# First feed-forward product: one 512-column matmul for both activation halves

## The chip, the cores and the metric

The kernel runs on one core of one Trainium2 chip. The metric is the device time of one execution in microseconds; three runs of the kernel before gave 367.62, 367.96 and 368.09 us. A profiled execution took 368.44 us, of which 366.5 us lie between its first and its last instruction (the span).

## What is computed

One layer of a decoder trunk over 256 tokens of width 1024, in float32:

```
h = rmsnorm(x, g_mix);  proj = h @ w_in            # q, k, v, u, two gates
o = causal attention(q, k, v), 8 heads of 64
cz = silu(layernorm(depthwise conv of 31 taps over a * sigmoid(g)))
x = x + (gate_a * (o @ w_attn_up) + gate_c * (cz @ w_conv_pw + b)) @ w_out
h = rmsnorm(x, g_ffn)
x = x + square(relu(h @ w_ff1)) @ w_ff2            # w_ff1 1024 x 4096, w_ff2 4096 x 1024
return rmsnorm(x, g_final)
```

The change touches `square(relu(h @ w_ff1))`.

## The kernel before

Every large product is made from two parts of each operand. A weight tile `raw` is cast to `w_hi`, and `w_lo = raw - w_hi`; an activation is split in the same way. A product is then the sum of three matmuls on TensorE: high weight times low activation (the cross term), high times high, and low weight times high activation. `b_hi` and `b_lo` hold the two parts of the transposed activation h, each as 128 partitions x 8 chunks of K x 256 tokens.

Weights come in units of 1 MB: SyncE (SP) loads `raw[slot]` (4 slots) as soon as VectorE has made the `w_lo` of the unit that used the slot before; ScalarE casts `w_hi` once TensorE is done with that slot (`used`); VectorE subtracts. TensorE waits for both (`hi_made`, `lo_made`).

The feed-forward part has 8 blocks of 512 hidden columns. `up` (line 995) makes one half of K of the first product: for each of 4 column groups c of 128 hidden columns, which have one PSUM bank each (banks 4 to 7), and for each of 4 chunks k it issues three 256-column matmuls, lines 1001, 1002 and 1003, into the first 256 columns of the bank. Two units (j = 0 and 1) make a block, 96 matmuls. The weights are the stationary side here. Two further units (j = 2 and 3) multiply the hidden values of a block with w_ff2: 24 matmuls of 512 columns each, in `products`, lines 801, 802 and 805, into banks 0 to 3, which collect all 8 blocks.

Block 0 of the first product comes ahead of the loop (line 1010). Then four matmuls with a zero operand (line 1016) open the accumulation of banks 0 to 3, so that all products can add to them. The loop of 7 turns (line 1018) makes in turn i the first product of block i + 1 (j = 0, 1) and then the second product of block i (j = 2, 3). The second product of block 7 follows the loop.

Between the two products stands this chain for each block. ScalarE (`relu_out`, line 508) takes the relu of two PSUM banks at a time into `hid`: the first pair when TensorE has done c = 1 of the second unit (`ff1_half`), the second when the unit is done. VectorE squares `hid` into `hid_sq` (`hidden_square`, lines 737 and 749). In the next turn, after the second products of the turn before, ScalarE casts `hid_sq` to `a_hi` (`hidden_high`, line 519) and VectorE makes `a_lo` (`hidden_low`, line 743). TensorE waits for `relu_made` ahead of j = 0 (line 1025), since the banks have to be read before they are written again, and for `f_lo` ahead of j = 2 (line 1029).

Each engine runs its instructions in the order in which they are written. In a turn VectorE has: `w_lo` and `hidden_low` (j = 0), `w_lo` and `hidden_square` (j = 1), `w_lo` (j = 2), `w_lo` (j = 3). ScalarE has the casts and `hidden_high`, `relu_out` at the same places. GpSimd does nothing in this part.

Of the kernel before, what the change touches and what calls it, by code (L numbers as in the profile page):

```python
# [6 lines left out]
P = 128  # L7
T = 256
TT = T // P
D = 1024  # L10
KD = D // P
# [7 lines left out]
HK = 4  # L19
# [17 lines left out]
FB = F // W  # L37
U_LOOP = U_FF + 2
# [23 lines left out]
F32R = mybir.dt.float32r  # L62
BF16 = mybir.dt.bfloat16
ALU = mybir.AluOpType
ACT = mybir.ActivationFunctionType
# [19 lines left out]
def build(nc, x, g_mix, w_in, b_glu, w_dw, b_dw, ln_g, ln_b, w_conv_pw, b_conv_pw,  # L85
# [35 lines left out]
    with ExitStack() as ctx:  # L121
        def sb(name, shape, dt=F32):
            return ctx.enter_context(nc.sbuf_tensor(name, shape, dt))

        def sem(name):
            return ctx.enter_context(nc.semaphore(name))
# [3 lines left out]
        w_hi = sb("w_hi", [P, SLOTS, HK, W], F32R)  # L130
        w_lo = sb("w_lo", [P, SLOTS, HK, W], F32R)


        a_hi = sb("a_hi", [P, KD, T], F32R)
        a_lo = sb("a_lo", [P, KD, T], F32R)
        b_hi = sb("b_hi", [P, KD, T], F32R)
        b_lo = sb("b_lo", [P, KD, T], F32R)
        res = sb("res", [P, TT, D])
        nat = sb("nat", [P, TT, D])
        gates = sb("gates", [P, 2, TT, D])  # L140
# [18 lines left out]
        zero_b = sb("zero_b", [P, W], BF16)  # L159
# [17 lines left out]
        hid = nat[:, 0, :].rearrange("p (c t) -> p c t", c=4)  # L177
        hid_sq = nat[:, 1, :].rearrange("p (c t) -> p c t", c=4)
        silu_x = zn[:, :, :].rearrange("p t c -> p (t c)").rearrange("p (c t) -> p c t", c=CC)

        ps = ctx.enter_context(nc.psum_tensor("ps", [P, 8, W], F32))
        TB, SB0 = 4, 6
# [78 lines left out]
        h_tr = sem("h_tr")  # L261
        h_hi = sem("h_hi")
        h_lo = sem("h_lo")
        relu_made = sem("relu_made")
        ff1_half = sem("ff1_half")
        square_made = sem("square_made")
        rsq_made = sem("rsq_made")
        f_hi = sem("f_hi")
        f_lo = sem("f_lo")
# [106 lines left out]
        def _(act):  # L376
# [71 lines left out]
            for n in range(U_LOOP):  # L448
# [32 lines left out]
                if n == S_SILU:  # L481
# [4 lines left out]
                    for half in range(2):  # L486
                        act.wait_ge(silu_made, half + 1)
                        pair = slice(2 * half, 2 * half + 2)
                        nc.scalar.copy(b_hi[:, CC + 2 * half:CC + 2 * half + 2], silu_x[:, pair]).then_inc(cz_hi, 1)
                if n in (U_CONV + 1, U_OUT):  # L490
                    col, bank = n - U_CONV - 1, (TB, SB0)[n - U_CONV - 1]
# [3 lines left out]
                if n in (U_OUT + 3, U_FF):  # L495
                    half = 0 if n == U_OUT + 3 else 1
                    act.wait_ge(h_tr, half + 1)
                    for c in range(4):
                        k = 4 * half + c
# [5 lines left out]
                        nc.scalar.activation(nat[:, t], res[:, t], ACT.Square,  # L505
                                             accum_out=sq_sum[:, 1, t:t + 1]).then_inc(sq_made, 1)

            def relu_out(blocks, units):

                for half in range(2):  # L510
                    if half == 0:
                        act.wait_ge(ff1_half, blocks)
                    else:
                        act.wait_ge(used, units)
                    pair = slice(2 * half, 2 * half + 2)
                    nc.scalar.activation(hid[:, pair], ps[:, TB + 2 * half:TB + 2 * half + 2, 0:T],  # L516
                                         ACT.Relu).then_inc(relu_made, 1)

            def hidden_high(dst, blocks):

# [1 line left out]
                nc.scalar.copy(dst[:, 0:4], hid_sq).then_inc(f_hi, 1)  # L522

            act.wait_ge(sq_made, 2 * TT)
            relu_out(1, U_LOOP)
            with act.Fori(0, FB - 1) as i:
                for j in range(4):
                    slot = (j + AHEAD_LOOP) % SLOTS

                    act.wait_ge(raw_full[slot], i * 16 + raw_count(U_LOOP + j + AHEAD_LOOP))  # L530
                    act.wait_ge(used, i * 4 + (U_LOOP + j + AHEAD_LOOP - SLOTS + 1))
                    nc.scalar.copy(w_hi[:, slot], raw[:, slot]).then_inc(hi_made, 1)  # L532
                    if j == 0:
                        act.wait_ge(used, i * 4 + U_LOOP)
                        hidden_high(a_hi, i + 1)
                    if j == 1:
                        act.wait_ge(square_made, i + 1)
                        relu_out(i + 2, i * 4 + (U_LOOP + 2))
            hidden_high(b_hi, FB)

            for t in range(TT):
# [12 lines left out]
        def _(dve):  # L554
# [12 lines left out]
            for pair in range(4):  # L567
                dve.wait_ge(xt_hi, 2 * pair + 2)
                for k in (2 * pair, 2 * pair + 1):
                    nc.vector.scalar_tensor_tensor(out=a_lo[:, k], in0=x_chunk(k), scalar=gmix[:, k:k + 1],  # L570
                                                   in1=a_hi[:, k].bitcast(F32), op0=ALU.mult,
                                                   op1=ALU.subtract).then_inc(xt_lo, 1)
# [13 lines left out]
            def conv_products(step):  # L586

                for m in conv_share(step):
                    tap, c = CONV[m]
                    if tap == 0:  # L590
                        nc.vector.tensor_scalar(conv[:, c], z[:, c, 0:T], dw[:, c:c + 1], vec[:, V_BDW + c:V_BDW + c + 1],
                                                ALU.mult, ALU.add).then_inc(conv_step, 1)
                    else:
                        dve.wait_ge(conv_step, conv_before(m) + 1)
                        w = tap * CC + c
                        nc.vector.scalar_tensor_tensor(out=conv[:, c], in0=z[:, c, tap:tap + T], scalar=dw[:, w:w + 1],  # L596
                                                       in1=conv[:, c], op0=ALU.mult, op1=ALU.add).then_inc(conv_step, 1)
# [33 lines left out]
            for n in range(U_LOOP):  # L631
                if n in GLU_AT:

                    dve.wait_ge(vec_made, 2)
                    for c in (2 * GLU_AT[n], 2 * GLU_AT[n] + 1):
                        dve.wait_ge(glu_sig, c + 1)
                        nc.vector.scalar_tensor_tensor(out=z[:, c, PAD:PAD + T], in0=ps[:, TB + c, 0:T],
                                                       scalar=vec[:, V_BGLU + c:V_BGLU + c + 1], in1=conv[:, c],
                                                       op0=ALU.add, op1=ALU.mult).then_inc(z_made, 1)
# [73 lines left out]
                if n in (U_OUT + 3, U_FF):  # L713
                    half = 0 if n == U_OUT + 3 else 1
# [18 lines left out]
                if n + AHEAD < U_LOOP + AHEAD_LOOP:  # L733
                    low(n + AHEAD)
                conv_products(n)

            def hidden_square(blocks):

                dve.wait_ge(relu_made, blocks * 2)
                dve.wait_ge(f_lo, blocks - 1)  # L740
                nc.vector.tensor_tensor(hid_sq, hid, hid, ALU.mult).then_inc(square_made, 1)  # L741

            def hidden_low(hi, lo, blocks):

                dve.wait_ge(f_hi, blocks)
                nc.vector.tensor_tensor(lo[:, 0:4], hid_sq, hi[:, 0:4].bitcast(F32), ALU.subtract).then_inc(f_lo, 1)

            dve.wait_ge(relu_made, 2)
            nc.vector.tensor_tensor(hid_sq, hid, hid, ALU.mult).then_inc(square_made, 1)
            with dve.Fori(0, FB - 1) as i:  # L750
                for j in range(4):
                    slot = (j + AHEAD_LOOP) % SLOTS
                    dve.wait_ge(hi_made, i * 4 + (U_LOOP + j + AHEAD_LOOP + 1))
                    nc.vector.tensor_tensor(w_lo[:, slot], raw[:, slot], w_hi[:, slot].bitcast(F32),  # L754
                                            ALU.subtract).then_inc(lo_made, 1)
                    if j == 0:
                        hidden_low(a_hi, a_lo, i + 1)
                    if j == 1:
                        hidden_square(i + 2)
            hidden_low(b_hi, b_lo, FB)  # L760
            dve.wait_ge(rsq_made, 1)
# [24 lines left out]
        def _(pe):  # L786
# [10 lines left out]
            def products(slot, k, hi, lo, bank, t, start, stop, low_sem=None):  # L797

                dst = ps[:, bank]
                tok = slice(t * P, t * P + P)  # L800
                nc.tensor.matmul(dst, lo[:, tok], w_hi[:, slot, k], start=start, stop=False)  # L801
                nc.tensor.matmul(dst, hi[:, tok], w_hi[:, slot, k], start=False, stop=False)  # L802
                if low_sem is not None:
                    pe.wait_ge(low_sem, 1)
                return nc.tensor.matmul(dst, hi[:, tok], w_lo[:, slot, k], start=False, stop=stop)  # L805
# [186 lines left out]
                          (lambda: res_transposed(0)) if half == 1 and col == 1 else None),  # L992
                         place=1 if half == 1 else HK - 1, tiles=True)

            def up(slot, j, between=None, place=0):

                for c in range(4):
                    cols = slice(c * P, c * P + P)
                    for k in range(HK):
                        dst, kk = ps[:, TB + c, 0:T], HK * j + k  # L1000
                        nc.tensor.matmul(dst, w_hi[:, slot, k, cols], b_lo[:, kk], start=kk == 0, stop=False)  # L1001
                        nc.tensor.matmul(dst, w_hi[:, slot, k, cols], b_hi[:, kk], start=False, stop=False)  # L1002
                        last = nc.tensor.matmul(dst, w_lo[:, slot, k, cols], b_hi[:, kk], start=False, stop=kk == KD - 1)  # L1003
                    if j == 1 and c == 1:
                        last.then_inc(ff1_half, 1)
                    if c == place and between is not None:
                        between()
                last.then_inc(used, 1)
# [3 lines left out]
                weights(U_FF + half)  # L1012
                up((U_FF + half) % SLOTS, half, (lambda: res_transposed(1)) if half == 0 else None)

            for bank in range(4):
                nc.tensor.matmul(ps[:, bank], zero_b[:, 0:P], zero_b[:], start=True, stop=False)

            with pe.Fori(0, FB - 1) as i:
                for j in range(4):

                    pe.wait_ge(hi_made, i * 4 + (U_LOOP + j + 1))
                    pe.wait_ge(lo_made, i * 4 + (U_LOOP + j + 1))
                    if j < 2:
                        if j == 0:
                            pe.wait_ge(relu_made, i * 2 + 2)
                        up(j, j)
                        continue
                    if j == 2:
                        pe.wait_ge(f_lo, i + 1)
                    for t in range(TT):  # L1030
                        for k in range(HK):
                            last = products(j, k, a_hi[:, k], a_lo[:, k], 2 * t + j - 2, t, False, False)
                    last.then_inc(used, 1)

            weights(U_LAST + 1)
            pe.wait_ge(f_lo, FB)
# [32 lines left out]
```

## Time and profile before

| what | value |
|---|---|
| median of 3 runs | 367.96 us (367.62 to 368.09) |
| profiled execution | 368.44 us |
| its span | 366.5 us |
| mean granted TensorE clock over the span | 0.99 |
| TensorE matmul busy | 355.6 us, 97% of the span |
| VectorE busy | 245.8 us, 67% |
| ScalarE busy | 174.9 us, 48% |
| GpSimd busy | 9.2 us, 3% |

PE is TensorE's matmul, PEld its weight load, DVE VectorE, ACT ScalarE, POOL GpSimd, SP SyncE; L1001 is line 1001 of the kernel. A matmul's duration in the profile covers its whole way through the array, and consecutive ones overlap; how fast a stream of them goes is read from the distance between their starts. `ps` is the PSUM tensor, `nat` holds `hid` and `hid_sq`.

### The profile page before, as it was taken

The numbers are of one execution on the slowest core, as the hardware profiler recorded it, in microseconds if no ns is written. First come the engines' busy times: TensorE is split into PE (matmuls) and PEld (weight loads), VectorE is DVE, ScalarE is ACT, GpSimd is POOL, SyncE is SP. The second block draws the span as 40 slices with busy tenths as digits, with TensorE's granted clock in tenths as the row PEclk, the third lists the DMA queues.
The fourth block names the chain that finished last, engine by engine and source line by source line (L and its number), as shares of the span: only waits on it lengthen the run. The fifth ranks groups of instructions, "written<-read, shape, count | busy, mean of one in ns | idle before, by whom it ended". The sixth has DMA issues, their size and how long they took to land.

```text
span 366.5 us, 5099 instructions
## 1 busy us (share of the span) xinstructions
PE 355.6 (97%) x2019; PEld 306.7 (84%) x2020; DVE 245.8 (67%) x298; ACT 174.9 (48%) x195; POOL 9.2 (3%) x18
## 2 busy tenths in 40 slices
PE   6999999999999999999999999999999999999993
PEld 3778888777788888888999899898998989989882
DVE  1779999898899779983837561736626375362734
ACT  3694454564493555353635643436344263541513
POOL 3000000000021000000000000000000000000000
PEclk9899999999999999999999999999999999999998
DMA  8998465533334563756364493671837628360003
GB/s 274 348 341 309 120 224 156 190 116 114 116 114 119 196 236 104 257 190 219 116 220 127 128 324 121 201 256 32 313 114 220 238 73 274 111 229 0 0 0 114
DMA packets 33993, 63.71 MB, mean 174 GB/s; under 512 B 1178, under 2 KB 5434, under 8 KB 33980
## 3 DMA queue, kind: packets, MB, share of 16 engines
q1 hardware_dynamic: 33676, 63.01, 51.7%
q10 hardware_dynamic: 304, 0.53, 0.4%
q8 instruction: 9, 0.15, 0.2%
q14 instruction: 4, 0.03, 0.0%
HBM read 62.48 MB, written 1.05 MB: 173 GB/s over the span
## 4 chain that ended last, share of the span: by engine, by line
PE 90%; DVE 5%; issue 2%; DMA 2%; ACT 0%; SPq 0%; POOLq 0%; POOL 0%
PE ps L805 20%; PE ps L801 20%; PE ps L802 19%; PE ps L1001 8%; PE ps L1002 8%; PE ps L1003 8%; PE ps L788 3%; DVE conv L596 2%; DMA raw<-in_w_in_dram 2%; DVE w_lo L558 1%; PE ps L863 1%; PE ps L893 1%; PE ps L866 1%; DVE smax L602 0%; DVE w_lo L575 0%
## 5 line engine op out<-in xcount | busy, mean ns | idle before, releaser
L801 PE MATMUL ps<-w_hi,a_lo 128*128 128x512 f32 x288 | 114.3, 397 | 2.5 <-DVE a_lo L570 2.5
L805 PE MATMUL ps<-w_lo,a_hi 128*128 128x512 f32 x288 | 113.0, 392 | 0.3 <-DVE w_lo L575 0.3
L802 PE MATMUL ps<-w_hi,a_hi 128*128 128x512 f32 x288 | 112.8, 392 | 0.0
L1001 PE MATMUL ps<-b_lo,w_hi 128*128 128x256 f32 x256 | 72.6, 284 | 0.0
L1002 PE MATMUL ps<-b_hi,w_hi 128*128 128x256 f32 x256 | 72.4, 283 | 0.0
L1003 PE MATMUL ps<-b_hi,w_lo 128*128 128x256 f32 x256 | 72.4, 283 | 0.0
L385 ACT CAST w_hi<-raw 128x2048 fp32r<-128x2048 f32 (+1 forms) x30 | 56.4, 1884 | 30.8 <-PE ps L805 26.5
L754 DVE TENSOR_TENSOR w_lo<-raw,w_hi 128x2048 fp32r<-128x2048 f32 x28 | 63.5, 2290 | 11.1 <-ACT w_hi L532 11.1
L558 DVE TENSOR_TENSOR w_lo<-raw,w_hi 128x2048 fp32r<-128x2048 f32 x29 | 66.0, 2282 | 5.1 <-ACT w_hi L385 5.0
L801 PEld LDWEIGHTS ps<-w_hi,a_lo 128*128 128x128 f32 x288 | 54.6, 190 | 13.3 <-DVE w_hi L564 2.7
L805 PEld LDWEIGHTS ps<-w_lo,a_hi 128*128 128x128 f32 x288 | 54.4, 189 | 12.3 <-DVE w_lo L575 0.8
L802 PEld LDWEIGHTS ps<-w_hi,a_hi 128*128 128x128 f32 x288 | 54.6, 190 | 10.6
L532 ACT CAST w_hi<-raw 128x2048 fp32r<-128x2048 f32 x28 | 52.7, 1910 | 7.5 <-PE ps L805 7.5
L596 DVE SCALAR_TENSOR_TENSOR conv<-z,dw,conv 128x256 f32<-128x256 f32 x120 | 50.7, 492 | 0.0
L1001 PEld LDWEIGHTS ps<-b_lo,w_hi 128*128 128x128 f32 x256 | 49.1, 192 | 0.6 <-ACT nat L516 0.3
L1002 PEld LDWEIGHTS ps<-b_hi,w_hi 128*128 128x128 f32 x256 | 49.1, 192 | 0.3
L1003 PEld LDWEIGHTS ps<-b_hi,w_lo 128*128 128x128 f32 x256 | 49.1, 192 | 0.0
L741 DVE TENSOR_TENSOR nat<-nat 128x1024 f32<-128x1024 f32 x7 | 8.6, 1225 | 46.4 <-ACT nat L516 46.4
L516 ACT ACTIVATE nat<-ps 128x512 f32<-128x512 f32 x16 | 9.6, 598 | 60.4 <-PE ps L1003 60.4
L801 PE MATMUL ps<-w_hi,b_lo 128*128 128x512 f32 x48 | 18.9, 393 | 0.0
L805 PE MATMUL ps<-w_lo,b_hi 128*128 128x512 f32 x48 | 18.7, 390 | 0.0
L802 PE MATMUL ps<-w_hi,b_hi 128*128 128x512 f32 x48 | 18.7, 389 | 0.0
(113 smaller groups left out, 227.1 us busy)
## 6 DMA issues: line engine op xcount, KB each, us to landing
raw<-in_w_ff_dram SPq DMA_DIRECT2D x32, 1024.0 KB, 5.5
raw<-in_w_in_dram SPq DMA_DIRECT2D x14, 1024.0 KB, 5.2
raw<-in_w_out_dram SPq DMA_DIRECT2D x4, 1024.0 KB, 5.1
raw<-in_w_in_dram SPq DMA_DIRECT2D x6, 512.0 KB, 7.8
raw<-in_w_attn_up_dram SPq DMA_DIRECT2D x2, 1024.0 KB, 5.0
raw<-in_w_conv_pw_dram SPq DMA_DIRECT2D x2, 1024.0 KB, 5.0
res<-in_x_dram SPq DMA_DIRECT2D x2, 512.0 KB, 3.8
raw<-in_w_in_dram SPq DMA_DIRECT2D x4, 256.0 KB, 5.6
```

The costliest lines, as they stand in the source:

```text
L385: nc.scalar.copy(w_hi[:, n % SLOTS, part], raw[:, n % SLOTS, part]).then_inc(hi_made, 1)
L532: nc.scalar.copy(w_hi[:, slot], raw[:, slot]).then_inc(hi_made, 1)
L558: nc.vector.tensor_tensor(w_lo[:, n % SLOTS], raw[:, n % SLOTS], w_hi[:, n % SLOTS].bitcast(F32), ALU.subtract).then_inc(lo_made, 1)
L596: nc.vector.scalar_tensor_tensor(out=conv[:, c], in0=z[:, c, tap:tap + T], scalar=dw[:, w:w + 1], in1=conv[:, c], op0=ALU.mult, op1=ALU.ad ...
L754: nc.vector.tensor_tensor(w_lo[:, slot], raw[:, slot], w_hi[:, slot].bitcast(F32), ALU.subtract).then_inc(lo_made, 1)
L788: return nc.tensor.transpose(dst, src, ident[0:src.shape[0], 0:src.shape[0]])
L801: nc.tensor.matmul(dst, lo[:, tok], w_hi[:, slot, k], start=start, stop=False)
L802: nc.tensor.matmul(dst, hi[:, tok], w_hi[:, slot, k], start=False, stop=False)
L805: return nc.tensor.matmul(dst, hi[:, tok], w_lo[:, slot, k], start=False, stop=stop)
L1001: nc.tensor.matmul(dst, w_hi[:, slot, k, cols], b_lo[:, kk], start=kk == 0, stop=False)
L1002: nc.tensor.matmul(dst, w_hi[:, slot, k, cols], b_hi[:, kk], start=False, stop=False)
L1003: last = nc.tensor.matmul(dst, w_lo[:, slot, k, cols], b_hi[:, kk], start=False, stop=kk == KD - 1)
```

## The change

`b_hi` and `b_lo` become the two halves of one tile `b_both`, chunk by chunk, so that 512 neighbouring columns hold the high and the low part of a chunk. `up` issues two matmuls where it issued three: `w_hi` times both halves into all 512 columns of the bank, and `w_lo` times the high half into the first 256. The cross term is therefore left in columns 256 to 511. ScalarE copies these to `hid` (in place of the relu), VectorE adds the first 256 columns to them (`hidden_sum`, two instructions a block), and the square becomes max(hid, 0) * hid in one instruction. TensorE's wait for `relu_made` ahead of j = 0 becomes two waits for `sum_made`, ahead of c = 0 and of c = 2. The zero matmuls go: the turn for i = 0 stands outside the loop, and its first second-product matmul of each bank starts the accumulation. The loop then runs from 1.

```diff
-        b_hi = sb("b_hi", [P, KD, T], F32R)
-        b_lo = sb("b_lo", [P, KD, T], F32R)
+        b_both = sb("b_both", [P, KD, 2, T], F32R)
+        b_hi, b_lo = b_both[:, :, 0], b_both[:, :, 1]
...
-            def relu_out(blocks, units):
+            def cross_out(blocks, units):
...
-                    nc.scalar.activation(hid[:, pair], ps[:, TB + 2 * half:TB + 2 * half + 2, 0:T],
-                                         ACT.Relu).then_inc(relu_made, 1)
+                    nc.scalar.copy(hid[:, 2 * half:2 * half + 2],
+                                   ps[:, TB + 2 * half:TB + 2 * half + 2, T:2 * T]).then_inc(cross_made, 1)
...
+            def hidden_sum(crosses):
+                for half in range(2):
+                    pair = slice(2 * half, 2 * half + 2)
+                    dve.wait_ge(cross_made, crosses + (half + 1))
+                    nc.vector.tensor_tensor(hid[:, pair], ps[:, TB + 2 * half:TB + 2 * half + 2, 0:T], hid[:, pair],
+                                            ALU.add).then_inc(sum_made, 1)
...
             def hidden_square(blocks):
-                dve.wait_ge(relu_made, blocks * 2)
-                dve.wait_ge(f_lo, blocks - 1)
-                nc.vector.tensor_tensor(hid_sq, hid, hid, ALU.mult).then_inc(square_made, 1)
+                dve.wait_ge(sum_made, blocks * 2)
+                nc.vector.scalar_tensor_tensor(out=hid_sq, in0=hid, scalar=0.0, in1=hid, op0=ALU.max,
+                                               op1=ALU.mult).then_inc(square_made, 1)
...
                     if j == 1:
+                        hidden_sum(i * 2 + 2)
+                        dve.wait_ge(f_lo, i + 1)
                         hidden_square(i + 2)
...
-            def up(slot, j, between=None, place=0):
+            def up(slot, j, between=None, place=0, sums=None):
...
+                    if sums is not None and c % 2 == 0:
+                        pe.wait_ge(sum_made, sums + (c // 2 + 1))
                     for k in range(HK):
-                        dst, kk = ps[:, TB + c, 0:T], HK * j + k
-                        nc.tensor.matmul(dst, w_hi[:, slot, k, cols], b_lo[:, kk], start=kk == 0, stop=False)
-                        nc.tensor.matmul(dst, w_hi[:, slot, k, cols], b_hi[:, kk], start=False, stop=False)
-                        last = nc.tensor.matmul(dst, w_lo[:, slot, k, cols], b_hi[:, kk], start=False, stop=kk == KD - 1)
+                        kk = HK * j + k
+                        nc.tensor.matmul(ps[:, TB + c], w_hi[:, slot, k, cols], b_both[:, kk].rearrange("p a t -> p (a t)"),
+                                         start=kk == 0, stop=False)
+                        last = nc.tensor.matmul(ps[:, TB + c, 0:T], w_lo[:, slot, k, cols], b_hi[:, kk],
+                                                start=False, stop=kk == KD - 1)
...
-            for bank in range(4):
-                nc.tensor.matmul(ps[:, bank], zero_b[:, 0:P], zero_b[:], start=True, stop=False)
-
-            with pe.Fori(0, FB - 1) as i:
+            def hidden_block(i, first):
                 for j in range(4):
...
                     if j < 2:
-                        if j == 0:
-                            pe.wait_ge(relu_made, i * 2 + 2)
-                        up(j, j)
+                        up(j, j, sums=i * 2 if j == 0 else None)
                         continue
...
-                            last = products(j, k, a_hi[:, k], a_lo[:, k], 2 * t + j - 2, t, False, False)
+                            last = products(j, k, a_hi[:, k], a_lo[:, k], 2 * t + j - 2, t, first and k == 0, False)
                     last.then_inc(used, 1)
+
+            hidden_block(0, True)
+            with pe.Fori(1, FB - 1) as i:
+                hidden_block(i, False)
```

## Rows read from the trace of the kernel before

**Rows 1.** Page, part 1: busy time of each engine, share of the span, instructions.

```profile
PE 355.6 (97%) x2019; PEld 306.7 (84%) x2020; DVE 245.8 (67%) x298; ACT 174.9 (48%) x195; POOL 9.2 (3%) x18
```

**Rows 2.** Page, part 4: the chain that ended last, share of the span by engine.

```profile
PE 90%; DVE 5%; issue 2%; DMA 2%; ACT 0%; SPq 0%; POOLq 0%; POOL 0%
```

**Rows 3.** Windows, one turn: PE, PEld, DVE, ACT, POOL busy, PEclk, DMA share, GB/s.

```profile
237.30:248.80 11.50, 11.50 (x97) 11.47 (x96) 3.52 (x2) 3.45 (x3) 0.00 (x0) 1.00 0.72 235
248.80:259.70 10.90, 10.90 (x50) 9.04 (x49) 8.01 (x4) 6.12 (x4) 0.00 (x0) 1.00 0.43 136
```

**Rows 4.** Timeline of TensorE over the same turn: start us, duration us, instruction.

```profile
237.33 0.28 PE L1001 MATMUL ps<-b_lo,w_hi 128*128 128x256 f32 x1
237.44 0.28 PE L1002 MATMUL ps<-b_hi,w_hi 128*128 128x256 f32 x1
...
248.72 0.28 PE L1003 MATMUL ps<-b_hi,w_lo 128*128 128x256 f32 x1
248.84 0.40 PE L801 MATMUL ps<-w_hi,a_lo 128*128 128x512 f32 x1
249.07 0.40 PE L802 MATMUL ps<-w_hi,a_hi 128*128 128x512 f32 x1
...
250.23 0.39 PE L801 MATMUL ps<-w_hi,a_lo 128*128 128x512 f32 x1
...
259.75 0.28 PE L1001 MATMUL ps<-b_lo,w_hi 128*128 128x256 f32 x1
```

**Rows 5.** Timeline ahead of the loop, TensorE, its weight load and ScalarE.

```profile
188.93 0.60 ACT L516 ACTIVATE nat<-ps 128x512 f32<-128x512 f32 x1 [3.60 <-PE ps L1003]
...
191.43 0.28 PE L1003 MATMUL ps<-b_hi,w_lo 128*128 128x256 f32 x1
191.78 0.81 PE L1016 MATMUL ps<-zero_b 128*128 128x512 bf16 x3
192.39 0.38 PE L1001 MATMUL ps<-b_lo,w_hi 128*128 128x256 f32 x1
192.62 0.28 PE L1002 MATMUL ps<-b_hi,w_hi 128*128 128x256 f32 x1
...
192.39 0.19 PEld L1001 LDWEIGHTS ps<-b_lo,w_hi 128*128 128x128 f32 x1 [0.30 <-ACT nat L516]
...
191.74 0.60 ACT L516 ACTIVATE nat<-ps 128x512 f32<-128x512 f32 x1 [2.22 <-PE ps L1003]
```

**Rows 6.** Timeline, the chain between the products: a turn, then the last block.

```profile
223.74 0.60 ACT L516 ACTIVATE nat<-ps 128x512 f32<-128x512 f32 x1 [5.70 <-PE ps L1003]
226.62 0.60 ACT L516 ACTIVATE nat<-ps 128x512 f32<-128x512 f32 x1 [2.28 <-PE ps L1003]
...
227.25 1.23 DVE L741 TENSOR_TENSOR nat<-nat 128x1024 f32<-128x1024 f32 x1 [6.89 <-ACT nat L516]
229.05 4.49 DVE L754 TENSOR_TENSOR w_lo<-raw,w_hi 128x2048 fp32r<-128x2048 f32 x2 [0.58 <-ACT w_hi L532]
...
345.56 1.22 DVE L746 TENSOR_TENSOR b_lo<-nat,b_hi 128x1024 fp32r<-128x1024 f32 x1
...
349.43 0.39 PE L801 MATMUL ps<-w_hi,b_lo 128*128 128x512 f32 x1
```

**Rows 7.** Lines by form: busy us, mean ns of one, idle before and its releasers.

```profile
L801 PE MATMUL ps<-w_hi,a_lo 128*128 128x512 f32 x288 | 114.3, 397 | 2.5 <-DVE a_lo L570 2.5
L532 ACT CAST w_hi<-raw 128x2048 fp32r<-128x2048 f32 x28 | 52.7, 1910 | 7.5 <-PE ps L805 7.5
L516 ACT ACTIVATE nat<-ps 128x512 f32<-128x512 f32 x16 | 9.6, 598 | 60.4 <-PE ps L1003 60.4
L741 DVE TENSOR_TENSOR nat<-nat 128x1024 f32<-128x1024 f32 x7 | 8.6, 1225 | 46.4 <-ACT nat L516 46.4
L768 DVE SCALAR_TENSOR_TENSOR res<-ps,rsq,res 128x512 f32<-128x512 f32 x4 | 3.0, 748 | 7.6 <-PE ps L805 7.6
L727 DVE TENSOR_TENSOR res<-ps,res 128x512 f32<-128x512 f32 x4 | 2.8, 689 | 6.9 <-PE ps L805 6.9
```

More of the change, by code:

```diff
@@ L263, in build @@
         h_lo = sem("h_lo")
-        relu_made = sem("relu_made")
+        cross_made = sem("cross_made")
+        sum_made = sem("sum_made")
         ff1_half = sem("ff1_half")
@@ L514, in relu_out @@
                         act.wait_ge(used, units)
-                    pair = slice(2 * half, 2 * half + 2)
-                    nc.scalar.activation(hid[:, pair], ps[:, TB + 2 * half:TB + 2 * half + 2, 0:T],
-                                         ACT.Relu).then_inc(relu_made, 1)
+                    nc.scalar.copy(hid[:, 2 * half:2 * half + 2],
+                                   ps[:, TB + 2 * half:TB + 2 * half + 2, T:2 * T]).then_inc(cross_made, 1)
             def hidden_high(dst, blocks):
@@ L524, in _ @@
             act.wait_ge(sq_made, 2 * TT)
-            relu_out(1, U_LOOP)
+            cross_out(1, U_LOOP)
             with act.Fori(0, FB - 1) as i:
@@ L537, in _ @@
                         act.wait_ge(square_made, i + 1)
-                        relu_out(i + 2, i * 4 + (U_LOOP + 2))
+                        cross_out(i + 2, i * 4 + (U_LOOP + 2))
             hidden_high(b_hi, FB)
@@ L746, in hidden_low @@
                 nc.vector.tensor_tensor(lo[:, 0:4], hid_sq, hi[:, 0:4].bitcast(F32), ALU.subtract).then_inc(f_lo, 1)
-            dve.wait_ge(relu_made, 2)
-            nc.vector.tensor_tensor(hid_sq, hid, hid, ALU.mult).then_inc(square_made, 1)
+            hidden_sum(0)
+            hidden_square(1)
             with dve.Fori(0, FB - 1) as i:
```

## The prediction

> **What bounds the kernel now.** I read four views, from coarse to fine. The busy shares come first: TensorE's matmuls cover 97% of the span, VectorE 67%, ScalarE 48% [rows 1]. A busy share alone does not prove a bound, so the chain that ended last comes next: 90% of it is TensorE [rows 2]. The stage the change works in is the feed-forward loop, so I then cut one turn of it into its two halves by windows. In the first product (237.30 to 248.80) and in the second (248.80 to 259.70) the matmuls fill the whole window, the granted clock is 1.00, the upper of the two levels (2.4 GHz), while VectorE works 3.52 of 11.50 us and 8.01 of 10.90 us, and the DMA share is 0.72 and 0.43 [rows 3]. Nothing but TensorE has a full window. The waits by line agree: ScalarE's casts in the loop waited only for TensorE to free a slot (7.5 us), never for a weight to arrive, and the matmul line L801 waited 2.5 us in the whole kernel, for `a_lo` of line 570 at the very start [rows 7]. So in this stage the end is set by how fast TensorE issues matmuls, and a step is worth what it takes from, or adds to, the distance between their starts.
>
> These distances need the timeline, since a single duration (0.28 or 0.40 us) overlaps with its neighbours. From 237.44 to 248.84 there are 95 starts of 256-column matmuls: 11.40 / 95 = 120.0 ns each. From 250.23 to 259.75 there are 42 starts of 512-column ones: 9.52 / 42 = 226.7 ns each [rows 4]. Twice the columns cost 1.89 times as much. A straight line through the two gives 0.417 ns a column (one column a cycle at 2.4 GHz) and a fixed 13.3 ns a matmul.
>
> **The change, part by part.**
>
> *Three matmuls become two.* The columns stay: 3 x 256 before, 512 + 256 after. What goes is one fixed price per group. Before, a group costs 3 x 120.0 = 360.0 ns; after, 226.7 + 120.0 = 346.7 ns; saved 13.3 ns. There are 8 blocks x 2 units x 4 column groups x 4 chunks = 256 groups, so 256 x 13.3 ns = 3.40 us. All of it is on the path, since TensorE waits for nothing here.
>
> The trace of before has no stream in which the two widths alternate, so this price needs bounds, and the seams between the stages are the nearest rows. A 256-column matmul that follows a 512-column one took 0.11 us to the next start (237.33 to 237.44); the first six 512-column ones behind a run of 256-column ones took (250.23 - 248.84) / 6 = 231.7 ns, the first 0.23 us [rows 4]. Best case 226.7 + 110 = 336.7 ns, saved 23.3 x 256 = 5.96 us. Worst case 231.7 + 120.0 = 351.7 ns, saved 8.3 x 256 = 2.12 us. Both seam effects at once give 231.7 + 110 = 341.7. I take 346.7: the two steady prices come from long runs, and the two seam effects pull against each other.
>
> Here a page speaks against the change. The Trainium skill (TensorE: Matmul & The Clock Gate, section Back-to-back issue gap) gives the distance of matmuls at the high clock as N/2.4 ns plus about 2.5 ns. By that a removed matmul frees 2.5 ns, the 256 of them an estimated 0.64 us in place of 3.40. The rows here disagree with its fixed term by both widths (120.0 against 109.2, 226.7 against 215.8), so I let the rows decide.
>
> *The zero matmuls and the wait behind them go.* Between the last matmul of block 0 (start 191.43, so its successor was due at 191.55) and the second of the loop (192.62, so a first one in step would have started at 192.50) lie 0.95 us: four zero matmuls, three of which the trace shows, and 0.30 us in which the weight load waited for the second relu [rows 5]. After the change the turn for i = 0 follows at once if the sums are there. The first copy starts when c = 1 of the last unit is done. That is 8 groups x 346.7 ns = 2.8 us ahead of the unit's end, and copy plus sum take 0.60 + 0.69 us [rows 7]. So c = 0 does not wait. The second copy starts about 0.2 us after the unit's end (191.43 + 0.12 = 191.55, copy at 191.74 [rows 5]); copy and sum end about 1.5 us after it, and TensorE reaches c = 2 only 2.8 us after it. Saved: 0.95 us. If something holds c = 0 after all, the 0.30 us stay or grow, and the least is nothing saved. It would fall below nothing only if the first sum ended over 0.95 us after the unit does. The start flags on the first products add no instruction.
>
> *ScalarE: copy for relu.* The same 128x512 out of two banks; I take the relu's 598 ns [rows 7]. The instructions beside it stay. It is hidden either way: in the loop TensorE does the second products, 10.9 us [rows 3], before it needs the banks again.
>
> *VectorE: two sums a block, and the square in another form.* A sum is a 128x512 add with one operand in PSUM, as line 727: 689 ns. The new square is a 128x1024 operation with max and multiply; the trace has no such row of this size, so its bounds are the old square, 1225 ns, and twice the 128x512 operation of the same form, 2 x 748 = 1496 ns [rows 7]; I take 1.28 us, nearer to the first, for the second counts a start twice. The first sum fits in the idle 6.89 us ahead of the old square. On the chain come 0.69 us for the second sum and 0.05 (at most 0.27) us for the square, so in the turn shown the square ends at about 227.25 + 0.69 + 1.28 = 229.2 us, where the next `w_lo` starts at 229.05 [rows 6]. That and what stands behind it in VectorE's order (two more `w_lo`, then `hidden_low`) start at most 0.4 us later: 0.69 + 0.27 us, less the 0.57 us that VectorE stood idle between 228.48 and 229.05. TensorE needs the first of these `w_lo` 10.9 us after the unit's end. The tightest place is the tail: `b_lo` was ready at 345.56 + 1.22 = 346.78 us, and TensorE used it at 349.43 [rows 6], 2.65 us of cover. Price of this part on the path: 0. If the cover were gone, it would cost up to 0.74 us once at the tail.
>
> *Waits, layout, loop.* The two waits for `sum_made` have the cover worked out above. The wait for `f_lo` between sum and square is for VectorE's own work earlier in the same turn. `b_hi` in pieces of 256 columns leaves all sizes as they are; cost 0. One turn outside the loop repeats its instructions; a turn's seam showed no gap (259.75 follows in step [rows 4]), so 0. SP's loads follow `lo_made`, and 4 MB a turn come in 22 us now and must in 22.4 - 32 x 0.0133 = 22.0 us; the DMA share has room [rows 3].
>
> **Sum.** 3.40 + 0.95 = 4.35 us. The profiled execution took 368.44 us, 366.5 of span and 1.94 around it; after the change 364.1, span 362.15. The median is 0.48 us below the profiled execution, so the forecast is 367.96 - 4.35 = 363.6 us.
>
> **The rivals.**
>
> *The wide pass behind a narrow one stays dear.* Every 512-column matmul now follows a 256-column one, as at the seam: 351.7 ns a group, 2.12 + 0.95 = 3.07 us, 364.9 us. For it: six in a row were slow at each seam. Against: they recover while the stream goes on, and the narrow one behind a wide one was early.
>
> *The seams' gain without their loss.* 336.7 ns a group: 5.96 + 0.95 = 6.9 us, 361.1 us. For it the 0.11 us row; against it, that the next row is back at 0.12.
>
> *The removed matmul frees hardly anything.* If nearly all of the fixed 13.3 ns stayed in the group, because it hangs on the columns and operands and not on the number of matmuls, only the 0.95 us and a fraction remain: about 366.5 us. Against: 120.0 and 226.7 ns differ by the columns alone. The Trainium skill's 2.5 ns (the page above) would come out here, at an estimated 366.4.
>
> *Slower: the new sum holds TensorE in each turn.* VectorE works in order, and the sums stand behind the `w_lo` of j = 1 and behind ScalarE's copy. If the second sum ended more than 10.9 + 2.8 = 13.7 us after the unit, TensorE would stand ahead of c = 2 in each of 7 turns. The gain is used up at 4.35 / 7 = 0.62 us of waiting a turn; with 1 us the time is 367.96 - 4.35 + 7 = 370.6 us. For it: one more step between TensorE and its banks, on an engine with 67% of busy time. Against: the sum should end 1.5 us after the unit, 12 us ahead of need.
>
> **How the numbers follow.** Forecast 0.80 (own range 362.9 to 364.6, which takes in a junction that saves nothing); dear wide pass 0.08; double gain 0.05; hardly anything 0.03; slower 0.04. The range 362.3 to 365.2 holds the forecast, the dear pass and a part of the double gain. A measurement of this kernel can tell 0.2%, 0.74 us, from no change. Forecast, dear pass and double gain are faster, and most of the fourth case; that gives 0.94 faster, 0.02 the same, 0.04 slower.
>
> **What would show it.** In the profile after: in `up`, starts of wide and narrow matmuls 346 to 347 ns a pair, 11.1 us for a block against 11.5. No L1016, and the first matmul of turn 0 in step with block 0. VectorE's sums within 2 us of the unit's end, TensorE's idle time before `up` at 0. I am wrong if pairs stay near 360 ns, or if TensorE waits for a sum.

## The result, and the profile after

The changed kernel takes 365.89 us (median of 6 runs, 365.24 to 366.68) against 368.20 us (367.62 to 368.57) for the kernel before in the same session: ratio 0.9935, 95% interval 0.9923 to 0.9948. It is faster by 2.3 us, where 4.35 was forecast; the direction was right, the size was about half (0.53), and the time lies above the range of the prediction. The profiled execution took 366.68 us, its span 364.7.

The busy shares hardly moved: TensorE still has 97%, and the chain that ended last is still its own. Page of the changed kernel, parts 1 and 4:

```profile
PE 353.4 (97%) x1760; PEld 292.7 (80%) x1760; DVE 256.2 (70%) x314; ACT 174.8 (48%) x195; POOL 9.2 (3%) x18
...
PE 89%; DVE 5%; issue 2%; DMA 2%; ACT 0%; SPq 0%; POOLq 0%; POOL 0%
```

The two halves of a turn by windows (busy of PE, PEld, DVE, ACT, POOL, then the clock, DMA share, GB/s), which answer to [rows 3]:

```profile
214.26:225.55 11.29, 11.29 (x66) 9.79 (x64) 4.21 (x3) 3.45 (x3) 0.00 (x0) 1.00 0.71 239
225.55:236.49 10.94, 10.94 (x50) 9.01 (x49) 8.62 (x5) 6.12 (x4) 0.00 (x0) 1.00 0.42 137
```

A turn takes 22.23 us in place of 22.42, and the matmuls fill it as before at the same clock. The first product takes 11.29 us, where 32 x 346.7 ns = 11.09 were forecast. The lines by form show no idle time ahead of the wide passes (below, the 512-column matmuls are the wide passes and the 256-column ones the narrow passes, and one of each is a pair):

```profile
L1013 PE MATMUL ps<-b_both,w_hi 128*128 128x512 f32 x256 | 90.8, 399 | 0.0
```

So TensorE waits for nobody; its passes themselves are further apart than I had put them. The timeline of TensorE in that turn shows where (start us, duration us):

```profile
214.60 0.40 PE L1013 MATMUL ps<-b_both,w_hi 128*128 128x512 f32 x1
214.83 0.28 PE L1015 MATMUL ps<-b_both,w_lo 128*128 128x256 f32 x1
214.95 0.40 PE L1013 MATMUL ps<-b_both,w_hi 128*128 128x512 f32 x1
215.19 0.28 PE L1015 MATMUL ps<-b_both,w_lo 128*128 128x256 f32 x1
215.31 0.40 PE L1013 MATMUL ps<-b_both,w_hi 128*128 128x512 f32 x1
...
215.66 0.40 PE L1013 MATMUL ps<-b_both,w_hi 128*128 128x512 f32 x1
...
225.20 0.40 PE L1013 MATMUL ps<-b_both,w_hi 128*128 128x512 f32 x1
```

From 214.60 to 225.20 there are 30 pairs: 10.60 / 30 = 353.3 ns each. Three pairs in a row take 0.35, 0.36 and 0.35 us, and then it repeats. The two steady prices of [rows 4] add up to 346.7 ns. Over these 30 pairs the records of the trace give a wide pass 236.0 ns up to the next start (226.7 steady) and a narrow one 117.3 (120.0 steady): the wide pass costs 9.3 ns more than in a run, and the narrow one gives back only 2.7.

The other terms came out as forecast. At the first turn no zero matmul and no wait are left, and the pairs go on in step across the end of block 0:

```profile
191.65 0.40 PE L1013 MATMUL ps<-b_both,w_hi 128*128 128x512 f32 x1
...
192.01 0.40 PE L1013 MATMUL ps<-b_both,w_hi 128*128 128x512 f32 x1
...
192.36 0.40 PE L1013 MATMUL ps<-b_both,w_hi 128*128 128x512 f32 x1
```

Lines by form on VectorE and ScalarE, which answer to [rows 7]:

```profile
L741 DVE TENSOR_TENSOR nat<-ps,nat 128x512 f32<-128x512 f32 x16 | 11.1, 692 | 42.5 <-ACT nat L516 42.5
L748 DVE SCALAR_TENSOR_TENSOR nat<-nat 128x1024 f32<-128x1024 f32 x8 | 9.8, 1225 | 0.3
L516 ACT COPY nat<-ps 128x512 f32<-128x512 f32 x16 | 9.4, 588 | 57.5 <-PE ps L1015 57.5
```

A sum takes 692 ns (689 forecast), the new square 1225 (1280 forecast; the old one took 1225 too), the copy 588 (598). In the turn shown the second sum ends at 226.37 + 0.69 = 227.06 us, while TensorE needs it at c = 2 of the next turn, 2.8 us behind 236.49: 12 us of cover, as forecast. Timeline of VectorE:

```profile
226.37 0.69 DVE L741 TENSOR_TENSOR nat<-ps,nat 128x512 f32<-128x512 f32 x1 [2.12 <-ACT nat L516]
```

To add up the stage free of what comes ahead of it, I use the distance from the first matmul of `up` to the first second-product matmul of block 7. Before it is 349.43 [rows 6] less 179.18, after it is 347.66 less 179.84; timelines of TensorE, the kernel before first, the changed one second:

```profile
179.18 0.28 PE L1001 MATMUL ps<-b_lo,w_hi 128*128 128x256 f32 x1
```

```profile
179.84 0.39 PE L1013 MATMUL ps<-b_both,w_hi 128*128 128x512 f32 x1
...
347.66 0.39 PE L811 MATMUL ps<-w_hi,b_both 128*128 128x512 f32 x1
```

That is 170.25 and 167.82 us: 2.43 us saved. The span shows 1.8 only, since this execution entered the stage 0.66 us later: ahead of it stands code that is the same in both kernels, and the kernel's very first product waited 3.0 us for its activations (2.5 before).

### The profile page after: what moved, and what is told of

The parts are those of the page before. It is cut to its first block, busy times and chain, and to the rows that moved or that the text cites. A ratio compares the mean times of both kernels' runs of the same rounds, so it can differ in the third digit from the quotient of the medians.

```text
span 364.7 us, 4601 instructions
## 1 busy us (share of the span) xinstructions
PE 353.4 (97%) x1760; PEld 292.7 (80%) x1760; DVE 256.2 (70%) x314; ACT 174.8 (48%) x195; POOL 9.2 (3%) x18
## 4 chain that ended last, share of the span: by engine, by line
PE 89%; DVE 5%; issue 2%; DMA 2%; ACT 0%; SPq 0%; POOLq 0%; POOL 0%
PE ps L815 20%; PE ps L811 20%; PE ps L812 20%; PE ps L1013 16%; PE ps L1015 8%; PE ps L798 3%; DVE conv L596 2%; DMA raw<-in_w_in_dram 2%; DVE w_lo L558 1%; PE ps L873 1%; PE ps L903 1%; PE ps L876 1%; DVE smax L602 0%; DVE w_lo L575 0%; PE ps L987 0%
## 5 line engine op out<-in xcount | busy, mean ns | idle before, releaser
L1013 PE MATMUL ps<-b_both,w_hi 128*128 128x512 f32 x256 | 90.8, 399 | 0.0
L1015 PE MATMUL ps<-b_both,w_lo 128*128 128x256 f32 x256 | 71.9, 281 | 0.0
L1013 PEld LDWEIGHTS ps<-b_both,w_hi 128*128 128x128 f32 x256 | 48.1, 188 | 11.9
L1015 PEld LDWEIGHTS ps<-b_both,w_lo 128*128 128x128 f32 x256 | 48.3, 189 | 0.3
L741 DVE TENSOR_TENSOR nat<-ps,nat 128x512 f32<-128x512 f32 x16 | 11.1, 692 | 42.5 <-ACT nat L516 42.5
L516 ACT COPY nat<-ps 128x512 f32<-128x512 f32 x16 | 9.4, 588 | 57.5 <-PE ps L1015 57.5
L811 PE MATMUL ps<-w_hi,b_both 128*128 128x512 f32 x48 | 18.9, 393 | 0.0
L815 PE MATMUL ps<-w_lo,b_both 128*128 128x512 f32 x48 | 18.7, 390 | 0.0
L812 PE MATMUL ps<-w_hi,b_both 128*128 128x512 f32 x48 | 18.7, 389 | 0.0
L754 DVE TENSOR_TENSOR a_lo<-nat,a_hi 128x1024 fp32r<-128x1024 f32 x7 | 8.6, 1223 | 14.1 <-ACT a_hi L522 14.1
L522 ACT CAST a_hi<-nat 128x1024 fp32r<-128x1024 f32 x7 | 7.4, 1052 | 21.8 <-PE ps L815 21.6
```

The source lines that it names most:

```text
L741: nc.vector.tensor_tensor(hid[:, pair], ps[:, TB + 2 * half:TB + 2 * half + 2, 0:T], hid[:, pair], ALU.add).then_inc(sum_made, 1)
L1013: nc.tensor.matmul(ps[:, TB + c], w_hi[:, slot, k, cols], b_both[:, kk].rearrange("p a t -> p (a t)"), start=kk == 0, stop=False)
L1015: last = nc.tensor.matmul(ps[:, TB + c, 0:T], w_lo[:, slot, k, cols], b_hi[:, kk], start=False, stop=kk == KD - 1)
```

## The experiments

Theory A: a change of width between two passes costs, so that wide and narrow in turn are dearer than in runs. Rivals: B, the wide pass over `b_both` is dear in itself; C, two stationary blocks in turn cost, whatever the widths; D, the narrow pass waits for the columns that the wide one is writing in the same bank. And the second half of the account: is the first turn outside the loop worth its 0.95 us?

### Both parts alone

`x1_three_narrow` keeps all but the wide pass:

```diff
-nc.tensor.matmul(ps[:, TB + c], w_hi[...], b_both[:, kk].rearrange("p a t -> p (a t)"), start=kk == 0, stop=False)
+nc.tensor.matmul(ps[:, TB + c, T:2 * T], w_hi[...], b_lo[:, kk], start=kk == 0, stop=False)
+nc.tensor.matmul(ps[:, TB + c, 0:T], w_hi[...], b_hi[:, kk], start=False, stop=False)
```

> The new order (sums on VectorE, first turn outside the loop, no zero matmuls), but each group again with three 256-column matmuls: high weights times low half into columns 256 to 511, high times high and low times high into columns 0 to 255. This keeps all of the change but the wide pass. If the first group outside the loop is worth its 0.95 us and the sums on VectorE cost nothing, all theories expect 360 ns a group again and a time 0.95 us below the kernel before (ratio 0.9974), so about 1.5 us above the changed kernel. If the sums held TensorE, it would be above the kernel before.

Measured: 367.23 us against 368.08 before, ratio 0.9978 (0.9969 to 0.9987). By the distance above the stage takes 169.32 us (179.43 to 348.75), 0.93 us less than before. The first turn outside the loop, without zero matmuls, is worth its forecast, and the two sums a block cost nothing that the stage shows.

`x2_zeros_kept` undoes the other part:

```diff
-hidden_block(0, True)
-with pe.Fori(1, FB - 1) as i:
+for bank in range(4):
+    nc.tensor.matmul(ps[:, bank], zero_b[:, 0:P], zero_b[:], start=True, stop=False)
+with pe.Fori(0, FB - 1) as i:
```

> The changed kernel with the four zero matmuls put back and the loop running from 0 again; only the wide pass and the sums are left of the change. Expected: 0.9 us above the changed kernel, that is 1.5 us below the kernel before (ratio 0.996). Were the missing gain a loss at the loop (peeled turn, instruction supply), this kernel would lose nothing against the changed one, or win.

Measured: 366.53 us, ratio 0.9959 (0.9945 to 0.9972); the stage takes 168.47 us, 0.65 more than in the changed kernel. That is less than 0.9, and the timeline shows why: behind the zero matmuls the pairs of the first turn are faster.

```profile
191.09 1.04 PE L1044 MATMUL ps<-zero_b 128*128 128x512 bf16 x4
191.78 0.58 PE L1013 MATMUL ps<-b_both,w_hi 128*128 128x512 f32 x1
192.20 0.28 PE L1015 MATMUL ps<-b_both,w_lo 128*128 128x256 f32 x1
192.31 0.39 PE L1013 MATMUL ps<-b_both,w_hi 128*128 128x512 f32 x1
...
193.70 0.39 PE L1013 MATMUL ps<-b_both,w_hi 128*128 128x512 f32 x1
```

From 192.31 to 193.70 four pairs take 1.39 us, 347 ns each, the very price that was forecast, and it holds to the end of that block; a wide pass has 230 ns there and a narrow one 117, so lateness and gain cancel. The later turns of the same execution are back at 353.3. So the alternating stream has two steady prices, and I call what goes with them the fast and the slow pattern. This came out of a run that was made for something else, and the last two experiments go after it.

### Runs of one width

`x3_all_wide` makes every pass wide; `x4_grouped` keeps the passes and orders them in runs (its edit in short form; `wide` and `narrow` are the two matmuls of a group):

```diff
# x3_all_wide
-last = nc.tensor.matmul(ps[:, TB + c, 0:T], w_lo[...], b_hi[:, kk], ...)
+last = nc.tensor.matmul(ps[:, TB + c], w_lo[...], b_both[:, kk].rearrange("p a t -> p (a t)"), ...)
# x4_grouped
-for c in range(4): for k in range(HK): wide(c, k); narrow(c, k)
+for c in range(4): for k in range(HK): wide(c, k)
+for c in range(4): for k in range(HK): narrow(c, k)
```

> The narrow pass of each group is made wide as well: low weights times both halves, 512 columns (this adds the low times low term, so 256 columns more a group). Theory A, a pass is dear because its width differs from the one before it: no difference is left, each pass takes 226.7 ns, 453.3 ns a group, and the time is 256 x 100 ns = 25.6 us above the changed kernel, 391.5 us. Theory B, the wide pass is dear in itself here (over b_both, with w_hi as the stationary side): about 236 ns a pass, 472 ns a group, 30.4 us above, 396 us.

Measured: 391.11 us in one run, and the starts of two neighbours as theory A has it. Timeline of TensorE:

```profile
195.17 0.39 PE L1015 MATMUL ps<-b_both,w_lo 128*128 128x512 f32 x1
195.40 0.39 PE L1013 MATMUL ps<-b_both,w_hi 128*128 128x512 f32 x1
...
203.11 0.39 PE L1013 MATMUL ps<-b_both,w_hi 128*128 128x512 f32 x1
```

From 195.40 to 203.11 there are 34 passes at 226.8 ns. Neither `b_both`, nor the two stationary blocks in turn, nor writing the same bank twice costs anything at equal widths; B falls, and C and D with it as far as equal widths can tell.

> The same matmuls as in the changed kernel, in another order: in each unit first the 16 wide passes, then the 16 narrow ones. Theory A (alternation): a seam costs what it cost in the kernel before (the first five wide passes behind narrow ones 27 ns together, the first narrow one 7 ns early), so a unit takes 16 x 346.7 + 20 = 5.57 us in place of 16 x 353.3 = 5.65: 16 units save 1.4 us, 364.5 us (ratio to the kernel before 0.990). Theory B (the wide pass is dear in itself): 353.3 ns a pair as before, the time of the changed kernel.

Measured: 365.27 us (365.15 to 365.40), ratio 0.9924 (0.9910 to 0.9937). The turns do what theory A says, 22.01 us, but the total stays 0.8 us above the expectation. One line of the timeline names the loss: at the first turn TensorE now waits for the first sum, since its column groups become whole only 8 narrow passes ahead of the block's end. That start was due at 189.31 + 16 x 0.12 = 191.23 us and came at 191.98, 0.75 us late.

```profile
189.31 2.07 PE L1021 MATMUL ps<-b_both,w_lo 128*128 128x256 f32 x16
191.98 0.47 PE L1013 MATMUL ps<-b_both,w_hi 128*128 128x512 f32 x1 [0.59 <-DVE nat L741]
```

`x5_grouped_mirrored` mends that, by the narrow passes first in the second unit:

```diff
-for wide in (True, False):
+for wide in ((True, False) if j == 0 else (False, True)):
```

> As x4_grouped, but the second unit of a block makes its 16 narrow passes first and its 16 wide ones last. The narrow runs of both units then meet, a block has one seam from narrow to wide in place of two, the second products follow wide passes, and the first sum of block 0 is asked for 1.8 us ahead of the block's end in place of 1.0, so that the 0.75 us for which x4_grouped stood at the first turn go. Theory A (alternation): a turn takes 32 x 346.7 + 48 x 226.7 + about 20 ns = 21.99 us against 22.24 in the changed kernel; with 8 blocks 1.9 us below the changed kernel, 364.0 us, ratio to the kernel before 0.989. If it is not below 365.0, seams are not what is missing.

Measured: 364.05 us (363.85 to 364.58) against 368.12 before, ratio 0.9883 (0.9857 to 0.9908): the fastest kernel here. The stage takes 166.07 us (179.66 to 345.73), 4.18 less than before; the forecast had been 4.35 with no price for a seam. Timeline of a turn, in which runs of one width are merged:

```profile
213.76 3.79 PE L1015 MATMUL ps<-b_both,w_hi 128*128 128x512 f32 x16
217.39 4.00 PE L1019 MATMUL ps<-b_both,w_lo 128*128 128x256 f32 x32
221.22 3.82 PE L1015 MATMUL ps<-b_both,w_hi 128*128 128x512 f32 x16
224.88 0.39 PE L811 MATMUL ps<-w_hi,a_lo 128*128 128x512 f32 x1
...
235.76 1.52 PE L1015 MATMUL ps<-b_both,w_hi 128*128 128x512 f32 x6
```

The turn takes 22.00 us (213.76 to 235.76; 21.99 expected). 16 wide passes ahead of the narrow run take 3.63 us (226.9 ns each), the same 16 behind it 3.66: one seam costs 0.03 us a turn. 32 narrow ones take 3.83 us, 119.7 each.

### Which pairs are dear

`x6_equal_384` and `x7_448_320` split the 768 columns of a group differently, `x8_other_bank` shifts the narrow pass by one column group, so that the bank changes at every pass (edits in short form):

```diff
# x6_equal_384 (x7_448_320: 0:448 and 0:320)
-matmul(ps[:, TB + c], w_hi, both);  matmul(ps[:, TB + c, 0:256], w_lo, b_hi)
+matmul(ps[:, TB + c, 0:384], w_hi, both[:, 0:384]);  matmul(ps[:, TB + c, 0:384], w_lo, both[:, 0:384])
# x8_other_bank
-wide(c, k); narrow(c, k)
+wide(c, k); narrow(c - 1, k)
```

> The two passes of a group get the same width, 384 columns each, in the same order and with the same two stationary blocks (columns 384 to 511 of the bank are not written then, and 128 columns of the low half are taken with the low weights). The columns of a group stay 768. Theory A (a change of width costs): 2 x 173.3 = 346.7 ns a group, the time 1.7 us below the changed kernel, 364.2 us. Theory C (two stationary blocks in turn, or two passes in place of three, cost 6.7 ns a group whatever their width): 353.3 ns, the time of the changed kernel.

Measured: 363.86 us, one run. Timeline:

```profile
219.01 0.33 PE L1014 MATMUL ps<-b_both,w_hi 128*128 128x384 f32 x1
219.18 0.33 PE L1016 MATMUL ps<-b_both,w_lo 128*128 128x384 f32 x1
...
220.74 0.33 PE L1014 MATMUL ps<-b_both,w_hi 128*128 128x384 f32 x1
```

Five pairs in 1.73 us, 346 ns: the same columns, the same stationary blocks, two passes a group, and no surcharge in the steady stream. C falls.

> Wide and narrow passes in turn as in the changed kernel, but the narrow pass belongs to the column group before, so that two passes in a row never write the same PSUM bank (the first four passes of a unit are wide, the last four narrow). Theory A (alternation): the turns still take 353.3 ns a pair, the time is within 0.3 us of the changed kernel. Theory D (the narrow pass waits for the wide one's columns in the same bank): 346.7 ns a pair, 1.5 us below the changed kernel, 364.4 us.

Measured: 365.13 us, one run, 0.8 us below the changed kernel's median, so a little outside what was expected (0.3 us); where wide and narrow stand in turn, the pairs take what they took. Of the 0.8 us the stage shows 0.44 (178.73 to 346.11, 167.38 us), since 4 of the 16 groups of a unit do not alternate here; the rest is one run against a median. Timeline:

```profile
219.93 0.28 PE L1012 MATMUL ps<-b_both,w_lo 128*128 128x256 f32 x1
...
220.27 0.28 PE L1012 MATMUL ps<-b_both,w_lo 128*128 128x256 f32 x1
...
220.99 0.28 PE L1012 MATMUL ps<-b_both,w_lo 128*128 128x256 f32 x1
```

219.93 to 220.99 is 1.06 us for three pairs, 353 ns, though in this stretch no pass writes the bank of the pass before it. D falls.

> Widths 448 and 320 in turn (the same 768 columns; 64 columns of the cross term are left out, 64 low times low added). If the price grows with the difference of the widths (128 columns here, 256 in the changed kernel), a group takes about 350 ns, 365.0 us; if any change of width costs the same, 353.3 ns, 365.9 us; if only a pass as short as 256 columns costs, 346.7 ns, 364.2 us.

Measured: 364.73 us, one run. None of the three expectations holds as it stands, for both prices occur. Timeline, in block 0 and then in the turn for i = 1:

```profile
183.78 0.37 PE L1014 MATMUL ps<-b_both,w_hi 128*128 128x448 f32 x1
...
186.96 0.37 PE L1014 MATMUL ps<-b_both,w_hi 128*128 128x448 f32 x1
...
219.68 0.37 PE L1014 MATMUL ps<-b_both,w_hi 128*128 128x448 f32 x1
...
221.76 0.37 PE L1014 MATMUL ps<-b_both,w_hi 128*128 128x448 f32 x1
```

9 pairs in 3.18 us are 353.3 ns each; 6 pairs in 2.08 us are 346.7. It is no price by the difference of the widths, but again the same two prices, and here the turns from i = 1 on have the lower one.

### What picks the pattern

Two kernels put something between the second products and the next first product: one zero matmul, or a standstill (edits in short form).

```diff
# y1_zero_ahead
+if j == 0: pe.wait_ge(sum_made, i * 2 + 1)
+if j == 0: nc.tensor.matmul(ps[:, TB], zero_b[:, 0:P], zero_b[:], start=True, stop=True)
# y2_stall_ahead
+if j == 0: pe.wait_ge(f_hi, i + 1)
```

> In x2_zeros_kept the whole first turn, behind the zero matmuls and a wait, ran at 346.7 ns a pair, the other turns at 353.3. Here one zero matmul (bf16, 512 columns) stands ahead of the first product of every turn of the changed kernel. Theory E (the stream has two patterns, and what stands ahead of it picks one; a zero matmul picks the fast one): 346.7 ns a pair in all turns, which pays back 0.21 of the 0.2 to 0.3 us that a zero matmul costs a turn; time within 0.7 us of the changed kernel. Theory F (it was the wait): 353.3 ns a pair as in the changed kernel, and 7 x 0.25 = 1.7 us more.

Measured: 366.17 us, one run (the kernel before took 369.05 beside it, also one run). Timeline of TensorE in one turn:

```profile
213.69 0.39 PE L1035 MATMUL ps<-zero_b 128*128 128x512 bf16 x1
213.72 0.58 PE L1013 MATMUL ps<-b_both,w_hi 128*128 128x512 f32 x1
...
214.61 0.39 PE L1013 MATMUL ps<-b_both,w_hi 128*128 128x512 f32 x1
...
224.66 0.40 PE L1013 MATMUL ps<-b_both,w_hi 128*128 128x512 f32 x1
```

214.61 to 224.66 is 29 pairs at 346.6 ns, and every turn has this price. The zero matmul buys the fast pattern and costs what it brings: the stage takes 167.80 us (179.28 to 347.08), against 167.82 in the changed kernel.

> The changed kernel, but TensorE waits ahead of the first product of every turn for the high part of the hidden values (f_hi), which comes about 1.2 us after the second products of the turn before, so TensorE stands still for that long in each turn. Theory F (a standstill picks the fast pattern): 346.7 ns a pair in all turns; 6 x 1.2 us lost less 7 x 0.2 won, about 372 us. Theory E: 353.3 ns a pair, about 373 us. The pair distance decides, not the time.

Measured: 380.34 us, one run, and the fast price in all turns too, in the first of them once the clock is back:

```profile
221.43 0.49 PE L1013 MATMUL ps<-b_both,w_hi 128*128 128x512 f32 x1 [1.29 <-ACT a_hi L522]
...
221.87 0.40 PE L1013 MATMUL ps<-b_both,w_hi 128*128 128x512 f32 x1
...
222.56 0.40 PE L1013 MATMUL ps<-b_both,w_hi 128*128 128x512 f32 x1
```

221.87 to 222.56 is two pairs in 0.69 us. So E and F are both right, and neither excludes the other: behind a bf16 matmul, or behind a standstill of 1.29 us, the pairs run at 346.7 ns, while they settle at 353.3 when they follow the 512-column passes of the second product directly. Not every interruption does it. In block 0, in the changed kernel and in x2 alike, eight 128-column transposes stand between the fourth and the fifth pair, and behind them the pairs are slow. In x2 there are 25 from 181.89 to 190.72, 353.2 ns each, before the zero matmuls turn the same stream to the fast price:

```profile
180.32 1.03 PE L798 MATMUL ps<-ident,res 128*128 128x128 f32 x8
...
181.89 0.40 PE L1013 MATMUL ps<-b_both,w_hi 128*128 128x512 f32 x1
...
190.72 0.40 PE L1013 MATMUL ps<-b_both,w_hi 128*128 128x512 f32 x1
```

Theory A therefore holds in part: the dear price needs unequal widths in turn (x3, x6), but unequal widths alone do not bring it (x2, x7, y1, y2).

The time of y2 was missed by 8 us. The forecast had counted six waits of 1.2 us. In the first turn TensorE waited 3.94 us besides, and the granted clock fell while it stood still, from 1.00 to 0.50, the lower of the two levels (1.2 GHz): the mean of 0.79 from 191 to 196 us shows that it was down before TensorE went on at 195.44. The next seven pairs took 640 ns each (196.22 to 200.70). Windows:

```profile
188.00:191.00 3.00, 3.00 (x19) 2.59 (x18) 0.69 (x1) 0.59 (x1) 0.00 (x0) 1.00 0.52 131
191.00:196.00 5.00, 1.06 (x5) 0.67 (x4) 3.81 (x3) 4.25 (x4) 0.00 (x0) 0.79 0.34 131
196.00:200.00 4.00, 4.00 (x14) 3.41 (x13) 3.65 (x3) 0.99 (x1) 0.00 (x0) 0.50 0.54 185
```

## Why the prediction was wrong

- **The bound was right.** TensorE's stream sets the end before and after. No new wait was found in the changed kernel: in the loop TensorE waits for nothing, and the sums are 12 us ahead of need, as worked out. The slower rival (the sum holding TensorE) fell; it appeared only in `x4_grouped`, where the order was changed.
- **The junction from block 0 to the first turn was right.** 0.95 us forecast, 0.93 measured by `x1_three_narrow`.
- **VectorE, ScalarE, layout, waits: right,** at nothing on the path.
- **The failed step is "Three matmuls become two", the term 256 x 13.3 ns = 3.40 us.** It measured 256 x (360.0 - 353.3) = 1.7 us, and 1.50 us once the seams are counted: of the 2.43 us of the stage, 0.93 are the junction's. The remainder of 0.2 goes where the second products follow the pairs; their half of a turn takes 10.94 us in place of 10.91. The step added two prices from two pure streams, and said that the two seam effects pull against each other. In the loop they did not cancel: the wide pass lost 9.3 ns, the narrow one gave back 2.7, and a group took 6.7 ns more than the steady sum. Where they did cancel (x2, y1, y2), a group took the 346.7 ns of the forecast. So the step missed that the price of such a stream depends on what stands ahead of it. With the passes in runs of one width the price of the step is nearly there: x5 saves 169.32 - 166.07 = 3.25 us against x1, where 3.40 were forecast for the step.
- **The bounds did not hold either.** 353.3 lies beyond the 351.7 of the worst case by 1.6 ns, and 1.50 us is less than its 2.12. That bound was the mean of six wide passes in a row, the last of which had already recovered; in the loop every wide pass follows a narrow one. The dear wide pass, the first rival, came nearest (364.9 us); I gave it 0.08 against the forecast's 0.80, because the wide passes recover within a run. There is no run to recover in. But it does not say why the same passes are not dear in x2, y1 and y2. Of the prediction's two signs of being wrong, pairs near 360 ns and a wait for a sum, neither came: 353.3 lies halfway.
- **0.24 us of the miss is the base:** the kernel before measured 368.20 in the session of the comparison, 367.96 in the three runs shown.

By the fixed 2.5 ns of the Trainium skill (TensorE: Matmul & The Clock Gate, section Back-to-back issue gap) the wide pass would have brought an estimated 0.64 us. The section gives that figure for a single matmul, and says that a stream in which weight loads and matmuls come in pairs, as they do here (x1760 each in the page above), is spaced by both. The runs show 1.50 us, and 3.25 with the passes in runs, so for this stream the traces here do not agree with 2.5 ns a matmul.

What stays open: what inside TensorE holds the pattern. Shown is that the slow one needs unequal widths in turn (x3, x6), that neither the bank (x8) nor the stationary block (x3, x6) makes it, that a pattern lasts to the end of its block, and two things that bring the fast one, a bf16 matmul (x2, y1) and a standstill (y2). Whether a bf16 matmul does it by its type or by the pause behind it (the first pair in y1 took 0.54 us, 213.72 to 214.26) was not tried, nor how short a standstill would do. Why 448 and 320 columns fall into the fast pattern behind the second product and 512 and 256 do not was not tried. All pair distances come from one profiled execution of each kernel, with the same pattern in each of its loop turns.

## What to carry to other kernels

A price read from a stream of equal matmuls is a price for that stream. Where a change makes two widths alternate, look at the seams in the trace of before, take the dearer seam as a price to expect and not as the worst case (351.7 ns against 353.3 measured), and order the passes in runs of one width: here that was worth another 1.8 us (364.05 against 365.89). When passes are put in runs, ask again when the first result is whole; `x4_grouped` lost 0.75 us to a sum that came late.

## What the runs showed of the hardware

- The same alternating float32r stream ran at 346.7 or at 353.3 ns a pair of 512 and 256 columns, steadily to the end of its block (29 and 30 pairs counted), by what stood ahead of it: fast behind a bf16 matmul (y1) or a standstill of 1.29 us (y2), slow behind float32r passes of 512 columns or eight 128-column transposes (changed kernel, x2).
- One seam from 32 narrow to 16 wide passes cost 0.03 us; wide passes behind a narrow run were late for about five passes.
- While TensorE stood still for 3.94 us the granted clock fell from 1.00 to 0.50, and a pair then took 640 ns (y2, 196.22 to 200.70), which is its 768 columns at 1.2 GHz with nothing added; at 1.00 a pair takes 346.7 ns, 26.7 more than its 768 columns at 2.4 GHz. Behind the 1.29 us standstill of a later turn the pairs kept their distance (0.69 us for two).
